# Hybrid decoder block on eight cores: long item first in each head, column-wise 32x32 inversion fed by pair loads, attention values stored token-major

## The chip, the cores and the metric

The kernel runs on the 8 cores of one Trainium2 chip, one program per core. The time is the device time of the slowest core in microseconds. Every core computes the whole sequence's keys, values and delta-rule states for itself and writes two of the sixteen 128-token output tiles; no core talks to another.

## The reference

One layer: `x + RMSNorm_post(Mixer(RMSNorm_pre(x)))`, x of 2048 x 1024 in float32. One projection feeds three causal branches, each 512 wide:

```
A  gated DeltaNet, 4 heads of 128: conv4 + silu on q, k, v; chunked delta rule with a
   unit-lower-triangular solve per chunk; RMS norm; * silu(z)
B  differential attention, 4 heads, two softmax maps of 64 features each, ALiBi:
   p = softmax(s0) - lam * softmax(s1);  o = p @ v;  RMS norm; * silu(z)
C  short conv: b * conv3(c * x_in) * silu(z)
out = (sum over branches of sigmoid(gate_b) * (branch_b @ w_branch_b)) @ w_out
```

## The kernel before

Each float32 product on TensorE is made as three products of a high and a low part (`mm3`), so a block of a projection is 8 x 3 matmuls. Every engine has its program written out by hand; semaphores tie them. Stages, in order:

- **Full projections.** 16 units (`FULL`): k, v of the DeltaNet, then K, V of attention, each 128 features over all 2048 tokens in 4 blocks of 512 (`full_block`). VectorE takes each block out of PSUM (`take_block`). The weights of the next unit are loaded by SP (`load_wide`), their high part is made by ScalarE (`wide_high`), their low part by GpSimd (`wide_low`).
- **Beats.** The last 8 units (K and V) are 32 beats of one block each. In beats 2 to 17, PE also turns the keys of one chunk c (128 tokens, 4 heads) and makes its Gram product; ScalarE copies the turned keys (`ktok`) and makes the decays; VectorE multiplies both to the lower triangle (`chunk_low`, tile `dec`). SP's order in a beat: `load_wide` at the first beat of a unit, `load_gram` (kT of chunk c+1; then, after a wait for the landing of the low block of chunk c-3, `dec` of c+1), `load_blocks`, `store_ktok`, `store_low`.
- **Inversion.** In the beats VectorE also inverts the 32x32 diagonal blocks of 8 chunks at a time, 128 of them side by side, one per partition (`inverse_rows`): for row i a product with i x i elements, then a sum over the last axis. Even and odd columns go as two halves, so there are 61 products and 61 sums per batch. Batch 0 runs in beats 13 to 18, batch 1 in 20 to 27. The blocks come from DRAM by `load_blocks`, four DMAs of 1024 rows of 128 bytes.
- **V beats.** Beats 16 to 31 compute attention's values, features on partitions. VectorE writes them to `stage`, ScalarE's queue stores them to `v_saved` (head, feature, token), 2 KB per partition.
- **Chunk loop.** 16 steps of the delta rule (`load_chunk`), filled with "own" blocks: projections of only the core's 256 tokens (`own_block`, `load_own`; SP loads weights four blocks ahead).
- **Attention.** 8 items, two per head: an item is one 128-token tile of queries against 8 or 16 key tiles. In iteration j: `scores(j+1)` on PE, alibi and maximum on VectorE (`biased`), exp on ScalarE, the second map scaled by GpSimd (`second_map`), both maps joined by VectorE (`combine`), turned by PE (`turn_probs`), multiplied with the values (`weigh(j-1)`). At the first item of each head PE also turns the 16 tiles of the head's values (`turn_values`), ScalarE copies them to `v_rows`. Own blocks fill the iterations; three score banks.
- **Merge.** 24 units of branch times gate, then the output projection.

Of the kernel before, what the change touches and what calls it, by code (L numbers as in the profile page):

```python
# [28 lines left out]
P = 128  # L29
# [68 lines left out]
BEATS = [(u, rb) for u in range(BEAT_UNIT, len(FULL)) for rb in range(RB)]  # L98
DECS = 4
BATCH = 8  # L100
GRAM_FROM = 2
INV_FROM, INV_BEATS = (13, 20), (6, 8)
# [57 lines left out]
def inverse_groups(groups):  # L160

    cost = [0.4 + 2e-3 * i * i for i in range(SUB)]
    whole, out, so_far = sum(cost[1:]), [[] for _ in range(groups)], 0.0
    for i in range(1, SUB):
        out[min(groups - 1, int(so_far / whole * groups))].append(i)
        so_far += cost[i]
    return out
# [7 lines left out]

def item_blocks(j):
    return OWN_SLOTS[j % OWN_TILES] + 1
# [6 lines left out]
def turns_to_values(h):  # L184

    return (h + 1) * RB + sum(item_groups(j) for j in range(h * OWN_TILES + 1 if h else 0)) + max(0, h - 1)


def turns_to_probs(j):

    return max(1, (j + 1) // OWN_TILES) * RB + sum(item_groups(i) for i in range(j + 1)) + max(0, (j - 1) // OWN_TILES)
# [6 lines left out]
def build(nc, x_pieces, x_own, consts_in, vecs_in, w_full, w_ab_in, w_own, alibi_in, a_log, dt_bias, lam_vecs,  # L198
          norm_post, w_branch, w_out, out):
    with ExitStack() as ctx:  # L200
# [88 lines left out]

        def own_columns(block, slot):  # L290

            end = (slot + 1) * P - slot // (R // P) * R
            return block[:, end - PART:end]
# [67 lines left out]
        v_in = room("v_in", [P, SEQ])  # L361
# [4 lines left out]
        v_rows = room("v_rows", [P, TILES, P])  # L366
# [85 lines left out]
        v_saved = dram("v_saved", (H, P, SEQ))  # L452
# [9 lines left out]
        vec_ld, small_ld = sem("vec_ld"), sem("small_ld")  # L462
        x_ld = sems("x_ld", 2)
# [15 lines left out]
        x_ld_over = [64 + sum(32 if FULL[u][0] == "K" else 16 for u, _ in BEATS[n::RB]) for n in (2, 3)]  # L479
        gate_out = [(s, 0) for s in sems("gate_out", 2)] + list(zip(x_ld, x_ld_over)) + [(small_ld, 80)]  # L480

        def gate_stored(e, n, times):
# [21 lines left out]
                                        "alibi", "alibi_ld", "q_ld", "q_rest_ld", "v_ld")}  # L504
        k_ld = sems("k_ld", 2)
# [20 lines left out]
        def block_stored(n):  # L526

            pairs = [32 if FULL[BEATS[m][0]][0] == "K" else 16 for m in range(n % RB, n + 1, RB)]
# [87 lines left out]
        def _(sp):  # L616
# [79 lines left out]
            def load_values(h):  # L696
                sp.dma_start(v_in[:, :], v_saved[h]).then_inc(A["v_ld"], 16)
# [44 lines left out]
            for n, (u, rb) in enumerate(BEATS):  # L742
                if rb == 0 and u + 1 < len(FULL):
                    load_wide(WIDE.index(u + 1))
# [3 lines left out]
                if c == BATCH + 2:  # L748
                    load_blocks(0)
# [44 lines left out]

            load_own(4)
            load_chunk(0)
# [41 lines left out]
            def load_wb(n):  # L838
                d, b = UNITS[n]
                need(sp, M["mm"], n - WB_SLOTS + 1)  # L840
                if n < FIRST_WBS:

                    sp.wait_ge(A["score"], scores_before(OWN_TILES * (H - 1)))
                    sp.wait_ge(A["turned"], turns_to_values(H - 1))
# [18 lines left out]
            for j in range(-1, ITEMS + 1):  # L863
# [14 lines left out]
                if j == -1:  # L878
                    load_keys(1)
                h, t = j // OWN_TILES, j % OWN_TILES  # L880
                if t == 0 and 0 <= h < H - 1:

                    sp.wait_ge(A["turned"], turns_to_values(h))
# [31 lines left out]
        def _(pool):  # L915
# [32 lines left out]
            for n, (u, rb) in enumerate(BEATS):  # L948
# [10 lines left out]
                if rb == 1 and u + 1 < len(FULL):  # L959
# [44 lines left out]
            def second_map(j):  # L1004

                t, p = j % OWN_TILES, j % 2
# [27 lines left out]
        def _(pe):  # L1034
# [241 lines left out]
            def scores(j, m, groups):  # L1276
# [5 lines left out]
                for g in groups:  # L1282
# [5 lines left out]
                    for part in range(2):  # L1288
                        last = pe.matmul(bank[n % SCORE_BANKS][:, 0:w],  # L1289
                                         q_in[:, h, m, part, t * P:(t + 1) * P].bitcast(F32R),  # L1290
# [24 lines left out]
            def weigh(j, blocks):  # L1315
                h, t = j // OWN_TILES, j % OWN_TILES
                if blocks and blocks[0] == 0:

                    pe.wait_ge(A["turned"], turns[0])
                    if t == 0:  # L1320
# [1065 lines left out]
```

## Time and profile before

| | us |
|---|---|
| median of 3 runs | 863.18 (856.93 to 863.38) |
| the profiled execution | 856.74 |
| its span, slowest core | 854.9 |
| PE busy | 809.3 (95%) |
| VectorE busy | 495.3 (58%) |
| ScalarE busy | 344.4 (40%) |
| GpSimd busy | 360.5 (42%) |

All eight cores lie between 843.4 and 854.9 us. PE is busy nearly everywhere, so the reader looks for the stretches in which it waits, and for those in which its granted clock is below 1. On the time axis: full projections to about 216 us, beats to 423, chunk loop to 645, attention to 785, merge and output to the end. Other engines' idle time counts only where PE waits for them.

### The profile page before, as it was taken

The page shows a single profiled execution, that of the slowest core. Times are in us where ns is not written, and L with a number is a line of the kernel's source. Part 1 is how long each engine was busy: PE and PEld are TensorE (multiplying, and loading weights), DVE is VectorE, ACT ScalarE, POOL GpSimd, SP SyncE. Part 2 cuts the span into 40 slices and gives each one's busy share as a digit, 9 for nine tenths or more (in the row PEclk, how much of TensorE's full clock was granted, in tenths as well). Part 3 has the DMA queues.
Part 4 walks back from the last instruction along what each step waited for, and adds up shares of the span by engine and source line. Part 5 has one row for each costly group of instructions (what it writes and reads, how often), then busy time and mean ns, then how long its engine had stood idle before and what let it go on. Part 6 is the DMA issues. An engine that isn't in the chain of part 4 may idle for free.

```text
span 854.9 us, 13461 instructions; the slowest of 8 cores (843.4 to 854.9 us)
## 1 busy us (share of the span) xinstructions
PE 809.3 (95%) x5077; PEld 705.7 (83%) x5077; DVE 495.3 (58%) x910; ACT 344.4 (40%) x671; POOL 360.5 (42%) x221
## 2 busy tenths in 40 slices
PE   4999999999998989999989999999999699999997
PEld 3677888888887867888879999999999588989885
DVE  4893958655421249869563236464534466664883
ACT  5771212111455644400223342543234546556651
POOL 3781101111333424111356656665755646545610
PEclk9999999999999998999999999999999899999999
DMA  6521222223888998461486677866979856916971
GB/s 193 180 99 49 105 93 74 74 74 96 147 201 213 231 235 241 132 194 51 150 245 187 189 199 204 270 186 170 241 180 253 213 153 181 245 61 201 278 254 50
DMA packets 114192, 145.17 MB, mean 170 GB/s; under 512 B 32272, under 2 KB 80592, under 8 KB 110800
## 3 DMA queue, kind: packets, MB, share of 16 engines
q1 hardware_dynamic: 105984, 123.31, 52.1%
q10 hardware_dynamic: 8144, 21.01, 7.6%
q8 instruction: 41, 0.67, 0.3%
q14 instruction: 23, 0.19, 0.1%
HBM read 107.55 MB, written 36.73 MB: 169 GB/s over the span
## 4 chain that ended last, share of the span: by engine, by line
PE 73%; DMA 13%; DVE 7%; SPq 3%; issue 2%; ACT 2%; POOL 0%; DVEq 0%; ACTq 0%
PE bank L1037 18%; PE bank L1038 17%; PE bank L1039 17%; PE bank L1043 9%; DMA low_all<-dec 7%; DVE s_buf L1841 2%; DMA stage<-x_pieces 2%; DMA k_in<-k_parts 2%; PE bank L1289 2%; PE bank L1077 1%; DVE xT_lo L1841 1%; PE bank L1327 1%; PE bank L1312 1%; DVE inv_prod L1838 1%; PE bank L1264 1%
## 5 line engine op out<-in xcount | busy, mean ns | idle before, releaser
L917 POOL TENSOR_TENSOR w_r<-w_slot,w_r 128x1024 fp32r<-128x1024 f32 x68 | 170.4, 2506 | 223.1 <-ACT w_r L1430 220.4
L1037 PE MATMUL bank<-xT_hi,w_r 128*128 128x512 f32 x512 | 206.3, 403 | 11.4 <-DVE xT_lo L1841 9.7
L1038 PE MATMUL bank<-xT_lo,w_r 128*128 128x512 f32 x512 | 201.4, 393 | 0.0
L1039 PE MATMUL bank<-xT_hi,w_r 128*128 128x512 f32 x512 | 201.3, 393 | 0.0
L1430 ACT ACTIVATE w_r<-w_slot 128x1024 fp32r<-128x1024 f32 (+1 forms) x74 | 74.6, 1029 | 152.4 <-DMA w_slot<-w_full 79.8
L1037 PE MATMUL bank<-xo_hi,w_r 128*128 128x256 f32 (+1 forms) x448 | 132.2, 295 | 1.6 <-POOL w_r L917 1.6
L1038 PE MATMUL bank<-xo_lo,w_r 128*128 128x256 f32 (+1 forms) x448 | 127.1, 284 | 0.0
L1039 PE MATMUL bank<-xo_hi,w_r 128*128 128x256 f32 (+1 forms) x448 | 126.8, 283 | 0.0
L1037 PEld LDWEIGHTS bank<-xT_hi,w_r 128*128 128x128 f32 x512 | 97.8, 191 | 35.0 <-DVE xT_lo L1841 12.0
L1038 PEld LDWEIGHTS bank<-xT_lo,w_r 128*128 128x128 f32 x512 | 97.7, 191 | 20.5 <-issue 1.0
L1039 PEld LDWEIGHTS bank<-xT_hi,w_r 128*128 128x128 f32 x512 | 97.4, 190 | 20.9
L1037 PEld LDWEIGHTS bank<-xo_hi,w_r 128*128 128x128 f32 x448 | 85.4, 191 | 3.8 <-POOL w_r L917 2.0
L1038 PEld LDWEIGHTS bank<-xo_lo,w_r 128*128 128x128 f32 x448 | 85.4, 191 | 0.9 <-issue 0.5
L1039 PEld LDWEIGHTS bank<-xo_hi,w_r 128*128 128x128 f32 x448 | 85.3, 190 | 0.0
L1841 DVE SCALAR_TENSOR_TENSOR stage<-raw,vec,stage 128x2048 f32<-128x2048 f32 x24 | 66.6, 2777 | 0.9
L917 POOL TENSOR_TENSOR raw<-raw,stage 128x512 fp32r<-128x512 f32 x16 | 17.6, 1101 | 80.8 <-ACT stage L1430 80.8
L1838 DVE TENSOR_TENSOR inv_prod<-inv_Tt,inv_L 128x2 f32<-128x2 f32 (+45 forms) x122 | 44.2, 402 | 8.0 <-DMA inv_L<-low_all 7.9
L1838 DVE TENSOR_TENSOR state<-state_d,bank 128x512 f32<-128x512 f32 x14 | 9.6, 688 | 64.6 <-PE bank L1043 64.6
L917 POOL TENSOR_TENSOR pairM<-low,consts 128x512 f32<-128x512 f32 x16 | 21.0, 1311 | 61.3 <-DMA ktok<-ktok_all 61.3
L1841 DVE SCALAR_TENSOR_TENSOR xT_lo<-stage,vec,xT_hi 128x512 fp32r<-128x512 f32 x32 | 42.2, 1372 | 2.8 <-ACT xT_hi L1430 2.8
L1838 DVE TENSOR_TENSOR raw<-bank,rs_pre 128x512 f32<-128x512 f32 x36 | 23.8, 684 | 32.1 <-PE bank L1039 29.8
L2210 DVE CUSTOM_DVE_ANT_0 s_buf<-bank,alibi 128x512 f32<-128x512 f32 x48 | 30.9, 684 | 19.7 <-PE bank L1289 19.6
(229 smaller groups left out, 1432.5 us busy)
## 6 DMA issues: line engine op xcount, KB each, us to landing
w_slot<-w_own SPq DMA_DIRECT2D x56, 512.0 KB, 5.1
kv_saved<-stage ACTq DMA_DIRECT2D x8, 1024.0 KB, 4.1
k_in<-k_parts SPq DMA_DIRECT2D x8, 1024.0 KB, 10.0
w_slot<-w_full SPq DMA_DIRECT2D x14, 512.0 KB, 4.2
stage<-x_pieces SPq DMA_DIRECT2D x6, 1024.0 KB, 5.7
wb_raw<-w_branch SPq DMA_DIRECT2D x24, 256.0 KB, 4.6
kT<-kv_saved SPq DMA_DIRECT2D x16, 256.0 KB, 6.6
dec<-cum_rows SPq DMA_DIRECT2D x16, 256.0 KB, 5.6
```

Source lines behind the costliest of these rows:

```text
L917: return pool.tensor_tensor(out_, a, b, op)
L1037: pe.matmul(dst, lhs[0], rhs[0], start=first, stop=False)
L1038: pe.matmul(dst, lhs[0], rhs[1], start=False, stop=False)
L1039: return pe.matmul(dst, lhs[1], rhs[0], start=False, stop=last)
L1043: last = pe.matmul(dst[:, h * P:(h + 1) * P], lhs[:, h, :], rhs[:, h, :], start=True, stop=True)
L1077: last = pe.matmul(bank[AB_BANK + rb][0:4 * H, :], w_ab[:, k, :], x[:, k, rb * R:(rb + 1) * R], start=start, stop=stop)
L1264: last = pe.matmul(bank[2][0:HALF, h * HALF:(h + 1) * HALF], T11[:, h, :], Z2[:, h, :], start=True, stop=True)
L1289: last = pe.matmul(bank[n % SCORE_BANKS][:, 0:w], q_in[:, h, m, part, t * P:(t + 1) * P].bitcast(F32R), k_in[h % 2][:, m, g * R:g * R + w] ...
L1430: return act.activation(out_, in_, func, **kw)
L1838: return dve.tensor_tensor(out_, a, b, op)
L1841: return dve.scalar_tensor_tensor(out_, a, s, b, op0, op1)
L2210: dve.tensor_tensor_reduce(s_buf[p][:, m, g * R:g * R + w], bank[n % SCORE_BANKS][:, 0:w], alibi[t][:, g * R:g * R + w], 1.0, -3e38, ALU.a ...
```

## The change

Five things:

1. The order of the two items of a head is reversed (`item_tile`): the one with sixteen key tiles comes first.
2. `inverse_rows` works by columns: for column j, one product of (j+1) x (31-j) elements and one subtraction in place, still in two halves. The first batch's blocks come in pairs of chunks (`load_block_pair`, in the iterations c = 4, 6, 8, 10 of SP), four DMAs of 256 rows each. The two batches run in beats 14 to 19 and 21 to 27.
3. In the V beats VectorE writes the block to `v_turn_in` and turns it in 32x32 blocks into `stage`; `v_saved` is (head, token, feature), stored by four DMAs per beat in rows of 32 features. A head's values are then loaded as they are needed, into two buffers; `turn_values` and `take_values` are gone.
4. In SP, `load_wide` moves behind `load_gram`; `wide_high` and `wide_low` move from rb 1 to rb 2.
5. `load_chunk(0)` moves ahead of `load_own(4)`; `load_keys(1)` moves from the start of attention to the last own weights of the chunk loop.

```diff
-INV_FROM, INV_BEATS = (13, 20), (6, 8)
+INV_FROM, INV_BEATS = (14, 21), (6, 7)
+PAIR = 2
...
+def item_tile(j):
+
+    return OWN_TILES - 1 - j % OWN_TILES
...
             def load_values(h):
-                sp.dma_start(v_in[:, :], v_saved[h]).then_inc(A["v_ld"], 16)
+                need(sp, A["pv"], OWN_TILES * (h - 1))
+                sp.dma_start(v_rows[h % 2][:, :, :], v_saved[h].rearrange("(t p) f -> p t f", p=P)).then_inc(v_ld[h % 2][0], 16)
...
+            def load_block_pair(c):
+
+                for n in range(2):
+                    sp.wait_ge(low_st[n], 16 * (c + PAIR) // 2)
+                for s in range(SUBS):
+                    at, first = slice(s * SUB, (s + 1) * SUB), (s * BATCH + c) * H
+                    sp.dma_start(inv_L[first:first + PAIR * H, :, :], low_all[c:c + PAIR, :, at, at].rearrange(
+                        "c h i j -> (c h) i j")).then_inc(C["inv_ld"], 16)
...
             for n, (u, rb) in enumerate(BEATS):
-                if rb == 0 and u + 1 < len(FULL):
-                    load_wide(WIDE.index(u + 1))
                 c = n - GRAM_FROM
                 if 0 < c + 1 < TILES:
                     load_gram(c + 1)
-                if c == BATCH + 2:
-                    load_blocks(0)
+                if rb == 0 and u + 1 < len(FULL):
+                    load_wide(WIDE.index(u + 1))
+                if PAIR + 2 <= c <= BATCH + 2 and (c - 2) % PAIR == 0:
+                    load_block_pair(c - 2 - PAIR)
...
+            load_chunk(0)
             load_own(4)
-            load_chunk(0)
...
+                    if c == TILES and o == CHUNK_OWNS[c][2]:
+                        load_keys(1, [0])
+                    if c == TILES and o == CHUNK_OWNS[c][3]:
+                        load_keys(1, [1])
...
-                if rb == 1 and u + 1 < len(FULL):
+                if rb == 2 and u + 1 < len(FULL):
                     wide_low(WIDE.index(u + 1))
...
-            def turn_values(h, groups):
-                pe.wait_ge(A["v_ld"], 16 * (h + 1))
-                for g in groups:
-                    dst = turn_bank()
-                    for k in range(R // P):
-                        at = (g * (R // P) + k) * P
-                        last = pe.transpose(dst[:, k * P:(k + 1) * P], v_in[:, at:at + P], ident)
-                    last.then_inc(A["turn"], 1)
...
-                    act.dma_start(v_saved[h, :, cols], stage[0][:, cols]).then_inc(store_by[n % RB][0], 16)
+                    act.wait_ge(v_turned, vec_over + V_BEATS.index(n) + 1)
+                    for s in range(SUBS):
+                        rows = slice(s * SUB, (s + 1) * SUB)
+                        act.dma_start(v_saved[h, cols, rows].rearrange("(b r) f -> r b f", r=SUB),
+                                      stage[0][rows, cols].rearrange("r (b f) -> r b f", f=SUB)).then_inc(store_by[n % RB][0], 16)
...
+                if kind == "V":
+                    dve.wait_ge(evac, n + 1)
+                    dve.transpose(stage[0][:, cols], v_turn_in[:, :]).then_inc(v_turned, 1)
...
-                        inverse_step(half, tt(prods[half], inv_Tt[:, half:i:2, 0:i],
-                                              inv_L[:, i:i + 1, 0:i].to_broadcast([P, n, i]), ALU.mult))
+                        inverse_step(half, tt(prods[half], inv_Tt[:, half:j + 1:2, j:j + 1].to_broadcast([P, n, rest]),
+                                              inv_L[:, j + 1:SUB, j:j + 1].rearrange("p i o -> p o i").to_broadcast(
+                                                  [P, n, rest]), ALU.mult))
                     for half in halves:
                         dve.wait_ge(C["inv_step"], inv_last[half])
-                        inverse_step(half, dve.tensor_reduce(inv_Tt[:, half:i:2, i:i + 1], prods[half], AX.X, ALU.add,
-                                                             negate=True))
+                        below = inv_Tt[:, half:j + 1:2, j + 1:SUB]
+                        inverse_step(half, tt(below, below, prods[half], ALU.subtract))
```

## Rows read from the trace of the kernel before

**Rows 1.** The cores: span and mean granted TensorE clock.
```profile
core 6: 854.9 us, clock 0.985
```
**Rows 2.** Stretches: length, busy (xcount) of PE, PEld, DVE, ACT, POOL; PEclk, DMA share, GB/s.
```profile
280.00:300.00 20.00, 20.00 (x100) 17.13 (x99) 4.50 (x11) 12.65 (x49) 9.02 (x7) 0.93 0.94 236
...
320.00:340.00 20.00, 18.13 (x81) 15.16 (x81) 19.97 (x56) 8.88 (x37) 9.11 (x7) 0.83 0.86 233
...
680.00:700.00 20.00, 17.03 (x119) 15.98 (x120) 8.70 (x23) 7.48 (x11) 11.26 (x6) 0.86 0.53 169
```
**Rows 3.** Waits of PE, 200 to 440 us: us in total, times, longest.
```profile
PE bank L1130 <- DMA kT<-kv_saved: 5.8, 4, 2.9
PE bank L1043 <- DVE dec L1838: 4.1, 2, 2.2
```
**Rows 4.** SP's queue in order of time: start, us, DMAs issued.
```profile
267.74 0.56 SPq L619 DMA_DIRECT2D w_slot<-w_full  x1
...
302.97 6.03 SPq L725 DMA_DIRECT2D inv_L<-low_all  x4
...
428.96 4.11 SPq L792 DMA_DIRECT2D Ts<-diag  x4
...
456.68 1.80 SPq L792 DMA_DIRECT2D Ts<-diag  x4
```
**Rows 5.** Waits of SP's queue, 236 to 330 us.
```profile
SPq L210 <- DMA low_all<-dec: 56.0, 11, 8.2
```
**Rows 6.** Timeline of GpSimd and of PE after beat 7.
```profile
261.52 1.09 POOL L917 TENSOR_TENSOR raw<-raw,stage 128x512 fp32r<-128x512 f32 x1 [3.02 <-ACT stage L1430]
...
261.91 1.06 PE L1043 MATMUL bank<-kT 128*128 128x128 f32 x8
```
**Rows 7.** Costliest groups of VectorE, 305 to 423 us: busy, mean ns, idle before.
```profile
L1838 DVE TENSOR_TENSOR inv_prod<-inv_Tt,inv_L 128x2 f32<-128x2 f32 (+45 forms) x122 | 44.2, 402 | 8.0 <-DMA inv_L<-low_all 7.9
L2026 DVE TENSOR_REDUCE inv_Tt<-inv_prod 128x1 f32<-128x2 f32 (+45 forms) x122 | 34.5, 324 | 0.1
```
**Rows 8.** Timelines of VectorE, GpSimd and ScalarE in the beats.
```profile
320.07 2.57 DVE L1838 TENSOR_TENSOR inv_prod<-inv_Tt,inv_L 128x91 f32<-128x91 f32 x2
...
320.14 2.40 POOL L917 TENSOR_TENSOR w_r<-w_slot,w_r 128x1024 fp32r<-128x1024 f32 x1
...
349.06 1.04 ACT L1430 ACTIVATE w_r<-w_slot 128x1024 fp32r<-128x1024 f32 x1
...
358.68 2.14 ACT L1430 ACTIVATE inv_prod<-inv_Tt 128x1024 f32<-128x1024 f32 x1 [1.48 <-DVEq L2030]
```
**Rows 9.** DMA, 367.5 to 370.2 us, packets, MB, share; VectorE between two V beats.
```profile
q1 hardware_dynamic: 1632, 0.21, 64.6%
...
417.35 0.69 DVE L1838 TENSOR_TENSOR stage<-bank,rs_pre 128x512 f32<-128x512 f32 x1 [4.75 <-PE bank L1039]
```
**Rows 10.** Waits of PE, 640 to 790 us.
```profile
PE bank L1289 <- DMA k_in<-k_parts: 6.0, 1, 6.0
...
PE bank L1312 <- DVE s_buf L1841: 1.4, 4, 0.6
```
**Rows 11.** The chain that ended last, in order of time: start, us, what.
```profile
663.46 0.87 PE bank L1301 x8
...
668.23 14.31 DMA k_in<-k_parts
```
**Rows 12.** SP's queue at the end of the chunk loop.
```profile
654.86 0.33 SPq L671 DMA_DIRECT2D w_slot<-w_own  x1
...
667.60 1.24 SPq L693 DMA_DIRECT2D k_in<-k_parts  x2
```
**Rows 13.** VectorE's combine of sixteen tiles, two of four.
```profile
744.25 4.46 DVE L1841 SCALAR_TENSOR_TENSOR s_buf<-s_buf,att_small 128x2048 f32<-128x2048 f32 x1
...
770.68 2.35 DVE L1841 SCALAR_TENSOR_TENSOR s_buf<-s_buf,att_small 128x2048 f32<-128x2048 f32 x1 [0.80 <-POOL s_buf L1014]
```
**Rows 14.** PE, 436 to 450 us.
```profile
441.58 1.16 PE L1043 MATMUL bank<-Z,Ts 128*128 128x128 f32 x8 [2.00 <-ACT Z L1430]
```

More of the change, by code:

```diff
@@ L98 @@
 BEATS = [(u, rb) for u in range(BEAT_UNIT, len(FULL)) for rb in range(RB)]
+V_BEATS = [n for n, (u, _) in enumerate(BEATS) if FULL[u][0] == "V"]
+STORES = {"K": 16 * 2, "V": 16 * SUBS}
 DECS = 4
@@ L160, in inverse_groups @@
 def inverse_groups(groups):
-    cost = [0.4 + 2e-3 * i * i for i in range(SUB)]
-    whole, out, so_far = sum(cost[1:]), [[] for _ in range(groups)], 0.0
-    for i in range(1, SUB):
+    cost = [0.6 + 2e-3 * (SUB - 1 - i) * (i + 1) for i in range(SUB - 1)]
+    whole, out, so_far = sum(cost), [[] for _ in range(groups)], 0.0
+    for i in range(SUB - 1):
         out[min(groups - 1, int(so_far / whole * groups))].append(i)
@@ L360, in build @@
         V_AT = room.at
-        v_in = room("v_in", [P, SEQ])
+        v_rows = [room("v_rows0", [P, TILES, P])]
         K1_AT = room.at
@@ L365, in build @@
         VR_AT = room.at
-        v_rows = room("v_rows", [P, TILES, P])
+        v_rows.append(room("v_rows1", [P, TILES, P]))
         S_AT = room.at
@@ L451, in build @@
         k_parts = dram("k_parts", (2, H, P, SEQ))
-        v_saved = dram("v_saved", (H, P, SEQ))
+        v_saved = dram("v_saved", (H, SEQ, P))
         cum_rows = dram("cum_rows", (TILES, H, P))
@@ L462, in build @@
         vec_ld, small_ld = sem("vec_ld"), sem("small_ld")
+        v_turned, vec_over = vec_ld, 16
         x_ld = sems("x_ld", 2)
@@ L478, in build @@
         qa_done, qa_st = sem("qa_done"), sems("qa_st", 2)
-        x_ld_over = [64 + sum(32 if FULL[u][0] == "K" else 16 for u, _ in BEATS[n::RB]) for n in (2, 3)]
+        x_ld_over = [64 + sum(STORES[FULL[u][0]] for u, _ in BEATS[n::RB]) for n in (2, 3)]
         gate_out = [(s, 0) for s in sems("gate_out", 2)] + list(zip(x_ld, x_ld_over)) + [(small_ld, 80)]
@@ L526, in block_stored @@
         def block_stored(n):
-            pairs = [32 if FULL[BEATS[m][0]][0] == "K" else 16 for m in range(n % RB, n + 1, RB)]
+            pairs = [STORES[FULL[BEATS[m][0]][0]] for m in range(n % RB, n + 1, RB)]
             return store_by[n % RB][0], store_by[n % RB][1] + sum(pairs)
@@ L1348, in _ @@
             pe.wait_ge(Q["rs"], 2 * OWN_TILES)
-            turn_values(0, early)
             for o in owns[1:]:
                 own_block(o)
-            turn_values(0, late)
             for j in range(ITEMS + 1):
@@ L1373, in _ @@
                     turn_probs(j, late)
-                if t == 0 and 0 < h < H:
-                    own_part(owns[1], range(KT // 2))
-                    turn_values(h, early)
-                    own_part(owns[1], range(KT // 2, KT))
-                    turn_values(h, late)
-                else:
-                    for o in owns[1:]:
-                        own_block(o)
+                for o in owns[1:]:
+                    own_block(o)
                 if t == 0 and h:
@@ L1710, in turned @@
                   ).then_inc(A["turned"], 1)
-            def take_values(h, groups):
-                need(act, A["pv"], OWN_TILES * h)
-                for g in groups:
-                    turned(v_rows[:, g * (R // P):(g + 1) * (R // P), :])
             def exps(j, m):
@@ L1756, in _ @@
             early, late = range(RB // 2), range(RB // 2, RB)
-            for m, groups in enumerate((early, late)):
+            for m in range(MAPS):
                 exps(0, m)
-                take_values(0, groups)
             for j in range(ITEMS + 1):
@@ L1780, in _ @@
                         y_high(b)
-                if t == 0 and 0 < h < H:
-                    take_values(h, early)
                 if t == 0 and h:
                     head_squares(h - 1)
-                if t == 0 and 0 < h < H:
-                    take_values(h, late)
                 if t == 0 and h:
@@ L1873, in take_block @@
                     block_free(dve, BEATS.index((u, rb)))
-                    dst = stage[slot(u)][:, cols]
+                    need(dve, v_turned, vec_over + V_BEATS.index(BEATS.index((u, rb))))
+                    dst = v_turn_in[:, :]
                 else:
```

44 lines of the change are left out of this document (22 added, 22 removed).

## The prediction

> **What bounds the kernel now.** I read the cores first: the slowest one has 854.9 us at a granted clock of 0.985 [rows 1]. The chain on the page runs mostly over TensorE (PE), so only stretches in which PE waits or is throttled are worth anything, plus PE work that goes away. The table by stretches [rows 2] shows where: around 280 to 340 us, in the "beats" (32 PE blocks of the last 8 projections, with one Gram product per beat in between), and around 680 us, early in attention. The waits of PE in the beats are 5.8 us on the load of kT and 4.1 us on DVE's `dec` product [rows 3]. Behind the throttled stretches stand these waits: in 320 to 340 the clock is 0.83, so 0.17 x 20 = 3.4 us are lost beside the waits, in 280 to 300 it is 1.4 us. Then I read SP's own waits: 56 us of them, 11 times, for the landing of `low_all` [rows 5]. SP may load `dec` for chunk c+1 only when the low block of chunk c-3 has landed, so in beats 4 to 15 a round trip of the queue, not PE, paces the loads; the four inversion loads stand in it once with 6.03 us [rows 4]. In attention PE waits 6.0 us once for k_in of head 1 [rows 10], whose two transfers SP issues at 667.6 us [rows 12] and which land 14.31 us after 668.23 [rows 11]; clock 0.86 follows, 0.14 x 20 = 2.8 us [rows 2].
>
> **Values stored token-major.** PE loses 64 turns of v_in: 8 take 0.87 us on the chain [rows 11], so 64 take 7.0 us, in a stretch where PE is the bound: **-7.0**. ScalarE's 16 copies go too, off the path. What stands behind the removed turns loses cover. A sixteen-tile item must pass exp, GpSimd's scaling and DVE's combine before PE turns its probabilities; combine took 2.35 us clear and 4.46 us where GpSimd's weight pass began with it [rows 13]. The 1.7 us of turns per head was part of what PE did meanwhile. The loss lies between 0 and 4.46 - 2.35 = 2.1 us for each of three heads. PE waits for combine today four times, 1.4 us in sum [rows 10], so combine ends about when PE comes, and half of the 1.7 us of cover is missed; I take 0.8: **+2.4**.
> On the other side DVE gets 16 transposes of 128x512 in the V beats. No row shows one. The nearest row is the 128x512 product ahead of it, 0.69 us [rows 9]; bounds half and twice that, and I take 0.65, 10 us in all, beside PE. The V store becomes four DMAs of 512 packets of 128 B per beat. The inversion loads are such packets: 1632 of them held 64.6% of 16 engines for 2.7 us [rows 9], 17 ns each. 2048 x 17 ns / 16 = 2.2 us of the 5.44 us that a V beat lasts (0.69 busy and 4.75 idle on DVE between two blocks [rows 9]; 24 products, so 0.227 us each). Cost 0; the stores may run four beats late before DVE waits for a free stage. Their issue keeps ScalarE's queue 1.3 to 4 us per beat (four DMAs of 256 packets took 1.80 and 4.11 us [rows 4]), and its copies there have slack, save the last.
> The page "DMA: Bandwidth & Descriptors" of the Trainium skill (Specifications) says that transfers under 512 B are read, modified and written. As an estimate from that page, the store would take about twice the time of the load row, 4.4 us per beat, and still hide. No row here shows a write of 128 B to DRAM.
>
> **Column-wise inversion.** Row i made i x i products and summed them; column j makes (j+1)(31-j) products and subtracts them in place. Elements per batch and pass: 10416 before, 5456 after; the number of instructions stays 61 + 61. Both batches took 44.2 us of products and 34.5 us of sums [rows 7], 39 us per batch. The sums fit 61 x 0.1 us + 10416 x 1.04 ns = 16.9 us, so after it is 2 x (6.1 + 5.7) = 23.6 us per batch: 16 us less. The operand from inv_L now steps 32 elements. ScalarE's read with that step took 2.14 us where an unstepped one of the same size took 1.04 [rows 8]; if DVE pays likewise, a batch is 29 us, 10 less. Either way DVE, which is full between 320 and 340 us, gets room, and part of the 91-element product's 2.57 us, held beside GpSimd's 2.40 us pass [rows 8], becomes harmless. So PE's 4.1 us on `dec` and the 3.4 us of clock behind it go: **-7.5**.
> On ScalarE's 2.14 us: the page "SBUF — State Buffer" of the Trainium skill (Door 1, the note on cachelines) says that strides past 16 B pay. The trace agrees for ScalarE; no row shows a stepped DVE product of this size. With the rule DVE has 29 us per batch, without it 23.6; the sum for PE is the same.
>
> **Pair loads, and the order in SP.** One load of 4 x 1024 packets in beat 12 becomes four of 4 x 256 in beats 6, 8, 10, 12. It removes a stall of 6.03 us and puts four of 1.80 to 4.11 us [rows 4], the times of the four T loads of as many packets, into the same round trip, before `ktok` and `low` are stored: +7.2 to +16.4 against -6.0 for SP. Part is given back, as `dec` drains from the queue meanwhile. The wide weights now go behind kT and dec: kT no longer waits behind 512 KB (issued at 267.74 [rows 4], just ahead of the kT for which PE waited 2.9 of the 5.8 us), but the next low store does. And the low pass of these weights moves one beat later, from rb 1 to rb 2. In beat 6 GpSimd would start it after its k_low at 261.52 + 1.09 and need 2.4 us, 265.0 to 266; PE is through with beat 7 and its Gram product at 261.91 + 1.06 = 263.0 [rows 6], so it stands 2 to 3 us. This overlaps the wait for kT in the same beat. I take it that the kT waits change place rather than vanish, and cost 2.5 us more: **+2.5**. The bounds are wide: -7.2 (5.8 of waits and the 1.4 of clock gone with them) and +12.
>
> **Order in attention.** load_keys(1) is issued behind the last two own weights of the chunk loop (about 655 and 659 us, after 654.86 [rows 12]) instead of at 667.6. PE needs it at 676.6 = 682.6 - 6.0; with the observed 14.31 us it lands at 673: **-6.0 and -2.8** of clock. The queue is fullest just there, so it may be some us late: bound +3. Item 0 has sixteen tiles now: eight score groups through three banks, for each of which DVE needs about what its 128x512 product takes, 0.69 us [rows 9], where PE needs two products, 0.45, and a chain of long exp, scale and combine before the first turns. Bounds 0 and 4.5; I take **+2.2**. The last item is short, which shortens the tail before the merge by at most 2 us, as PE has other blocks there: **-1.0**.
>
> **load_chunk(0) ahead of load_own(4).** The chunk is issued at about 423 instead of 426; load_own(4) then waits behind its eight DMAs until about 430, and own block 4 starts some 2 us late. Against it, the weights of own 5 are issued earlier, as own 4's wait no longer holds the chunk, and PE's 2.00 us before the Z product, where ScalarE stood behind that weight, goes [rows 14]. Sum **0**, bounds -2 and +3.
>
> **Sum.** -7.0 + 2.4 - 7.5 + 2.5 - 6.0 - 2.8 + 2.2 - 1.0 = -17.2. The profiled execution took 856.7 us (span 854.9 and 1.8 around it): 839.5. The median of the three runs is 6.5 us above it, so 846.
>
> **Rivals.** (a) The forecast, 840 to 852: 0.5. (b) SP is freed in full: the kT waits and clock vanish (-7.2 instead of +2.5) and no cover is lost: 846 - 9.7 - 2.4 = 834. For it speaks that w_full stood in front of the worst kT; against it that 11 landings of low_all still pace SP. 0.17. (c) The beats give back what attention wins: each pair costs 4.1 us and the late low pass stalls PE at three unit starts: +12 instead of +2.5, 855 to 858, no measurable change. Speaks for it that nothing shortens the round trip itself. 0.24. (d) The 128 B stores are the slow side. Place: DMA engines in the V beats. From 5.44 x 16 / 2048 = 42 ns per packet, 2.5 times the load row, stores pile up; at 60 ns by 2.3 us per beat, 36 us at the end, of which four beats (22 us) are slack: +14, and the own weights stand behind what is left of them, the same 14 us less some 4 that two blocks in hand cover: +10, so 846 + 24 = 870. Against it: packets of 512 B are written today at rates like those of reads. 0.09. The page "DMA: Bandwidth & Descriptors" of the Trainium skill (Specifications, minimum for line rate) speaks for (d).
>
> **How the numbers follow.** The time of (a) is 846. The range 831 to 861 takes in (a), (b) and most of (c), leaving out (d) and its neighbours. About 1% (8.6 us) is what a measurement of this kernel can tell from no change. Faster by more: (a), (b) and a small part of (c), 0.72; within: most of (c), 0.18; slower: (d) and the worst of (c), 0.10.
>
> **What would show it.** Right: no transposes of v_in, PE in attention some 15 us shorter, k_in wait under 2 us, PE's wait for `dec` under 1 us, 61 + 61 inversion instructions per batch in 24 to 29 us. Wrong: PE waiting for weights (GpSimd's w_r) at beats 8, 12 or 16 for over 3 us each; kT waits over 8 us in sum; v_saved landings over 10 us; PE clock still 0.83 near 330 us.

## The result and the profile after

| | before | after |
|---|---|---|
| median of three executions, us | 863.2 | 880.2 |
| profiled execution, us | 856.7 | 880.2 |
| span, slowest core; mean of eight | 854.9; 848.6 | 878.4; 870.8 |

The changed kernel is slower: the ratio is 1.022, 95% interval 1.013 to 1.032, about 19 us. The forecast was 846. Executions in which a whole die ran at a lower clock, or which took over 1.5% longer than the fastest of their kernel, are left out; the profile of e3_inverse_stored_first is one of the latter, so its waits are not in the table of the experiments.

Where the time came in is seen by three marks, averaged over the eight cores of each profiled execution: VectorE's last scaling of a beat block, TensorE's (PE's) first score matmul, its first merge matmul. Before they lie at 420.1, 655.0 and 781.6 us, after at 437.0, 672.7 and 803.0. So the beats gave +16.9, own blocks and chunk loop +0.8, the attention +3.7, the rest +0.8. I had expected -5.0 in the beats and -12.2 in the attention. (The profile of before lies at the low end: in later executions on four chips its eight cores had 849.9 to 852.4 us on average, so a few us of these differences are the profile's.)

The slowest core in the view of [rows 1]:
```profile
core 4: 878.4 us, clock 0.976
```
Its stretches in the columns of [rows 2], with 400 to 420 added:
```profile
280.00:300.00 20.00, 14.78 (x62) 12.07 (x63) 3.73 (x9) 9.14 (x34) 6.16 (x6) 0.83 0.81 231
320.00:340.00 20.00, 16.96 (x86) 13.62 (x84) 17.14 (x57) 12.38 (x49) 10.16 (x7) 1.00 0.77 225
400.00:420.00 20.00, 10.32 (x40) 8.10 (x39) 19.90 (x72) 1.06 (x1) 2.56 (x1) 0.75 0.34 52
680.00:700.00 20.00, 12.25 (x72) 9.32 (x71) 10.09 (x28) 8.28 (x9) 10.88 (x5) 0.83 0.96 260
```
The clock near 330 us is back at 1.00, as forecast. But 280 to 300 is worse than in [rows 2], and 400 to 420 has PE busy for half of it. Before, the same stretch (core 6) was full:
```profile
400.00:420.00 20.00, 20.00 (x90) 16.57 (x89) 14.29 (x25) 4.14 (x3) 4.79 (x2) 1.00 0.42 144
```

Waits of PE, 200 to 440 us, then 640 to 790, against [rows 3, 10]:
```profile
PE bank L1055 <- POOL w_r L935: 15.1, 4, 9.7
PE bank L1061 <- DVE dec L1832: 6.6, 5, 2.1
PE bank L1148 <- ACT bank L1431: 3.5, 2, 3.3
...
PE bank L1307 <- DMA k_in<-k_parts: 6.2, 2, 3.5
PE bank L1321 <- DVE s_buf L1835: 5.3, 4, 4.6
PE bank L1307 <- DVE att_small L2210: 5.2, 2, 4.8
```
The kT waits are gone, and the wait for k_in of head 1 too. In their place stand GpSimd's weights, ScalarE's bank, item 0's chain, and k_in of heads 2 and 3.

**The 9.7 us at 404.** SP stores inversion batch 0; VectorE's timeline; ScalarE's queue and engine; GpSimd:
```profile
375.99 0.66 SPq L746 DMA_DIRECT2D diag<-inv_Tt  x1
376.69 0.67 SPq L749 DMA_DIRECT2D diag<-inv_prod  x1
...
389.44 0.91 DVE L2002 MEMSET inv_Tt<- 128x1024 f32 x1 [15.04 <-DMA diag<-inv_prod]
394.14 0.69 DVE L1832 TENSOR_TENSOR v_turn_in<-bank,rs_pre 128x512 f32<-128x512 f32 x1
394.86 0.71 DVE L1880 STREAM_TRANSPOSE stage<-v_turn_in 128x512 f32<-128x512 f32 x1
...
395.69 17.20 ACTq L1546 DMA_DIRECT2D v_saved<-stage  x16
412.99 1.06 ACT L1431 ACTIVATE w_r<-w_slot 128x1024 fp32r<-128x1024 f32 x1 [30.52 <-DMA v_saved<-stage]
...
414.12 2.56 POOL L935 TENSOR_TENSOR w_r<-w_slot,w_r 128x1024 fp32r<-128x1024 f32 x1 [29.21 <-ACT w_r L1431]
```
Read it backwards. PE wants weights that GpSimd finishes at 416.7; they wait for ScalarE's cast at 412.99; ScalarE is held by the value stores of four beats, as each waits for VectorE's transpose; VectorE is a backlog behind, because it stood 15.0 us for the store of batch 0. SP issued that store behind the four loads of batch 1 and three of weights: with INV_FROM at 14 and six beats, batch 0 is turned and stored in beat 20 where it was in 19, and so its store comes behind `load_blocks(1)` in the program. The granted clock of the stretch is 0.75, where it was 1.00.

**The pairs at 280.** SP's queue and ScalarE:
```profile
278.45 1.63 SPq L731 DMA_DIRECT2D inv_L<-low_all  x4
280.13 3.32 SPq L719 DMA_DIRECT2D ktok_all<-ktok_a  x1
...
288.66 0.60 ACT L1431 ACTIVATE ktok_a<-bank 128x512 f32<-128x512 f32 x1 [8.25 <-DMA ktok_all<-ktok_a]
```
The store of `ktok_a` stands behind the pair loads, ScalarE waits for it, and PE for ScalarE.

**Inversion.** VectorE, 305 to 435 us, both batches, against [rows 7]:
```profile
L1832 DVE TENSOR_TENSOR inv_prod<-inv_Tt,inv_L 128x110 f32<-128x110 f32 (+35 forms) x122 | 40.2, 370 | 0.3
L1832 DVE TENSOR_TENSOR inv_Tt<-inv_Tt,inv_prod 128x110 f32<-128x110 f32 (+35 forms) x122 | 25.2, 248 | 0.1
L1880 DVE STREAM_TRANSPOSE stage<-v_turn_in 128x512 f32<-128x512 f32 x14 | 10.0, 712 | 0.5
```
That is 32.7 us per batch, not 23.6 or 29, from 39.4: a gain of 6.7.

**Attention.** Two pieces of the chain that ended last:
```profile
676.49 13.57 DMA w_slot<-w_own
690.08 1.07 ACT w_r L1431
691.22 2.35 POOL w_r L935
693.57 1.87 POOL alibi L1028
695.59 1.98 POOL s_buf L1032
697.60 4.43 DVE s_buf L1835
...
720.87 0.97 PE bank L1307 x4
721.91 14.96 DMA k_in<-k_parts
```
An own weight takes 13.57 us to land (5.5 is the median of the 56); item 0's chain stands behind it in GpSimd's program. k_in(2) is issued at 721.27, behind a load_own whose slot PE frees at 720.87.

### The profile page after: what moved, and what is told of

Read it like the earlier page. It is cut to its first block, busy times and chain, and to the rows that moved or that the text cites. A ratio compares the mean times of both kernels' runs of the same rounds, so it can differ in the third digit from the quotient of the medians.

```text
span 878.4 us, 13403 instructions; the slowest of 8 cores (858.3 to 878.4 us)
## 1 busy us (share of the span) xinstructions
PE 807.7 (92%) x5013; PEld 700.1 (80%) x5013; DVE 503.4 (57%) x926; ACT 337.3 (38%) x655; POOL 362.5 (41%) x221
## 4 chain that ended last, share of the span: by engine, by line
PE 65%; DVE 13%; DMA 12%; issue 4%; ACT 3%; SPq 2%; POOL 1%; ACTq 0%; DVEq 0%; POOLq 0%
PE bank L1055 15%; PE bank L1057 15%; PE bank L1056 15%; PE bank L1061 10%; DMA k_in<-k_parts 3%; DVE inv_prod L1832 3%; DMA ktok_all<-ktok_a 3%; DVE s_buf L1835 2%; DMA low_all<-dec 2%; PE bank L1095 2%; DMA w_slot<-w_own 2%; PE bank L1307 1%; DMA diag<-inv_prod 1%; DVE gated L1832 1%; DVE inv_Tt L1832 1%
## 5 line engine op out<-in xcount | busy, mean ns | idle before, releaser
L1057 PE MATMUL bank<-xo_hi,w_r 128*128 128x256 f32 (+1 forms) x448 | 126.6, 283 | 0.0
L1307 PE MATMUL bank<-k_in,q_in 128*128 128x512 f32 x96 | 31.1, 448 | 11.4 <-DMA k_in<-k_parts 6.2
## 6 DMA issues: line engine op xcount, KB each, us to landing
k_in<-k_parts SPq DMA_DIRECT2D x8, 1024.0 KB, 11.5
```

The costliest lines, as they stand in the source:

```text
L1057: return pe.matmul(dst, lhs[1], rhs[0], start=False, stop=last)
L1307: last = pe.matmul(bank[n % SCORE_BANKS][:, 0:w], q_in[:, h, m, part, item_tile(j) * P:(item_tile(j) + 1) * P].bitcast(F32R), k_in[h % 2][ ...
```

## The experiments

The ratio is that of the runs to the kernel before on the same chip, with its 95% interval. The waits are PE's, in us, averaged over the eight cores of the profiled execution, in three stretches. The ratio goes by the slowest core, the waits by all eight.

| run | ratio | 216-345 | 345-470 | 640-810 |
|---|---|---|---|---|
| before | 1 | 8.8 | 2.3 | 11.0 |
| after | 1.022 (1.013-1.032) | 12.2 | 12.2 | 17.4 |
| e5_inv_alone | 0.999 (0.996-1.001) | 9.0 | 2.5 | 11.4 |
| f4_inv_pairs_last | 1.002 (0.999-1.004) | 9.9 | 3.0 | 12.3 |
| e6_values_alone | 1.005 (1.002-1.007) | 9.3 | 9.3 | 11.4 |
| e9_long_pieces | 0.998 (0.996-1.001) | 9.1 | 6.8 | 12.2 |
| e10_no_blocks_turned | 1.000 (0.998-1.003) | 8.9 | 6.8 | 11.3 |
| e1_pairs_last | 1.026 (1.019-1.032) | 8.8 | 11.7 | 17.6 |
| e2_wide_early | 1.020 (1.011-1.029) | 10.0 | 6.8 | 16.9 |
| e3_inverse_stored_first | 1.019 (1.012-1.027) | | | |
| e8_beats_mended | 1.007 (1.004-1.009) | 8.8 | 5.0 | 18.5 |
| e4_short_first | 1.014 (1.010-1.017) | 11.5 | 12.0 | 14.3 |
| f1_keys_late | 1.025 (1.020-1.029) | 13.7 | 11.7 | 14.8 |
| f2_keys_early_alone | 1.006 (1.003-1.010) | 9.5 | 2.4 | 14.0 |
| c1_mended_keys_ahead | 1.006 (1.003-1.009) | 8.5 | 4.8 | 15.6 |
| c2_mended_short | 1.006 (1.002-1.009) | 8.4 | 4.8 | 15.5 |
| f3_mended_keys_late_long | 1.010 (1.007-1.013) | 10.2 | 5.3 | 17.0 |
| c3_mended_short_keys_late | 0.995 (0.992-0.997) | 9.2 | 5.1 | 12.3 |

**The inversion alone**: the new products and updates in the kernel before.
```diff
-  tt(prods[half], inv_Tt[:, half:i:2, 0:i], inv_L[:, i:i + 1, 0:i]...)
+  tt(prods[half], inv_Tt[:, half:j + 1:2, j:j + 1]..., inv_L[:, j + 1:SUB, j:j + 1]...)
...
-  dve.tensor_reduce(inv_Tt[:, half:i:2, i:i + 1], prods[half], AX.X, ALU.add, negate=True)
+  tt(below, below, prods[half], ALU.subtract)
```


> The kernel before with the column-wise inversion alone (one load of the blocks per batch, batches begun in the same beats). Both theories: VectorE's batches shrink from 39 to about 24 us each and TensorE's waits for dec fall, so 854 to 858 us against 863 before. If it is 863, the inversion never bounded the beats and a step of the prediction worth -7.5 us falls.


No difference, so the expectation, which was the same under both theories, missed. PE's wait for `dec` is 4.3 us where it was 5.3 (means of the eight cores). To see whether the burst of block loads in SP was the real cause, they were spread into pairs behind the stores:
```diff
-                if c == BATCH + 2:
-                    load_blocks(0)
...
                     store_low(c - 2)
+                if PAIR + 2 <= c <= BATCH + 2 and (c - 2) % PAIR == 0:
+                    load_block_pair(c - 2 - PAIR)
```


> The kernel before with the column-wise inversion from pair loads that are issued behind their beat's stores. Theory A (SP's burst of four loads, 6.2 us near 301 us, and not VectorE's batches set the loss of the beats at 310 to 345 us): with the burst spread the beats lose less, 3 to 6 us less than the inversion alone, ratio 0.992 to 0.996. Theory B (the loss there is the DMA work itself, whichever beat issues it): ratio 0.997 to 1.001.


No gain either, so theory A falls; B's range is met within the interval, though its cause (DMA work as such) is not shown. VectorE and PE on one core, 300 to 320 and 216 to 345 us:
```profile
DVE inv_prod L1848 <- DMA inv_L<-low_all: 4.3, 1, 4.3
...
PE bank L1053 <- DVE dec L1848: 7.3, 1, 7.3
```
VectorE reaches the first step of batch 0 before the blocks have landed and stands 4.3 us, with the `dec` product behind it. That wait was there before, 3.0 to 5.0 us on the eight cores (the 7.9 us in the last column of [rows 7] are those of both batches), and shorter arithmetic doesn't touch it.

It explains 4.3 of PE's 7.3 us here, and not the later waits: before, PE waits for `dec` three times on most cores (about 2.3, 1.5 and 1.6 us), and ahead of the second and third VectorE works without a pause. What holds it there is seen in e5_inv_alone (core 4), in VectorE, GpSimd and PE:
```profile
316.24 3.51 DVE L1838 TENSOR_TENSOR inv_Tt<-inv_Tt,inv_prod 128x96 f32<-128x96 f32 x2
319.67 1.70 DVE L1838 TENSOR_TENSOR inv_prod<-inv_Tt,inv_L 128x115 f32<-128x115 f32 x2
321.30 0.43 DVE L1838 TENSOR_TENSOR inv_Tt<-inv_Tt,inv_prod 128x115 f32<-128x115 f32 x2
```
```profile
316.01 1.27 POOL L917 TENSOR_TENSOR raw<-raw,stage 128x512 fp32r<-128x512 f32 x1 [10.05 <-ACT stage L1430]
317.24 2.39 POOL L917 TENSOR_TENSOR w_r<-w_slot,w_r 128x1024 fp32r<-128x1024 f32 x1
319.59 1.31 POOL L917 TENSOR_TENSOR dec<-dec,consts 128x512 f32<-128x512 f32 x1
321.78 3.72 POOL L917 TENSOR_TENSOR raw<-raw,stage 128x512 fp32r<-128x512 f32 x1 [0.88 <-ACT stage L1430]
```
```profile
326.25 0.94 PE L1043 MATMUL bank<-kT 128*128 128x128 f32 x6 [2.00 <-DVE dec L1838]
```
A pass is one GpSimd instruction over a tile; a group, below, is what VectorE inverts in one beat. Two updates take 3.51 us beside GpSimd's passes, the next two 0.43. Taken one by one, the three long steps of VectorE (1.16, 2.43 and 1.46 us) each begin within 0.25 us of a pass and end up to 0.25 us behind it. The size of the step doesn't matter: in f4 (core 1) the same three passes meet steps of 30 and 58 elements, which last 1.12, 2.35 and 1.31 us. So a group of 26 steps took 8.3 us in f4 and 4.3 in e5, the next group of 20 took 5.3 and 9.7 (means of the eight cores): some 4 us move with the passes and do not shrink with the elements. PE's `dec` product stands behind the group that is hit. (It goes the other way too: the last GpSimd line is a pass like the first, but VectorE's steps beside it kept their length and the pass took 3.72 us.) No run takes the passes away, so this is read from the timelines alone.

Past these places, PE was full in all of 345 to 425 us on core 4 of the kernel before, so there the shorter inversion had nothing to free.

**The values alone**, everything else as before (row-wise inversion, short item first, late keys); the diff is the value part of the change.


> The kernel before with the value path alone: VectorE turns the values in 32x32 blocks, ScalarE's queue stores them as 128-byte pieces, TensorE's 64 turns of v_in go. Queue-order theory (the loss of the whole change sits in waits of in-order engines behind moved work): 856 to 860 us, as the turns were worth 7 us and little is behind the stores here. Traffic theory (39632 packets of the small stores slow the queues and every transfer beside them): 870 us or more, with value stores landing late and TensorE waiting for w_r by over 5 us between 380 and 420 us.


It lies between the two ranges, 4 us slower. The attention is 6.0 us shorter (120.6 against 126.6 between its two marks), so the turns gave nearly what they were priced at. But from VectorE's scaling of beat 11's block (at 290 us) to the first score matmul it takes 377.5 us for 364.6, and PE waits 7.3 us for w_r in 345 to 470, where it waited 1.3. Two runs split that. In the first the stores have pieces of 2 KB:
```diff
-  act.dma_start(v_saved[h, cols, rows].rearrange("(b r) f -> r b f", r=SUB), ...
+  act.dma_start(v_saved[h, cols, :].rearrange("(q c) f -> q (c f)", q=P)[rows, :], stage[0][rows, cols])
```


> The run with the value path alone (e6_values_alone), with the same four stores per block but in pieces of 2 KB instead of 128 bytes; the values come out in the wrong order in memory, so the attention's result is another. Theory A (VectorE's 16 turns and its backlog make the weights late): the time of e6_values_alone within 2 us, ratio 1.002 to 1.007. Theory B (the 128-byte pieces hold ScalarE's queue and the DMA engines): 4 to 8 us less, ratio 0.994 to 0.999.


In the second VectorE's turns go:
```diff
-                    dst = v_turn_in[:, :]
+                    dst = stage[0][:, cols]
...
-                    dve.transpose(stage[0][:, cols], v_turn_in[:, :]).then_inc(v_turned, 1)
+                    dve.sem_inc(v_turned, 1)
```


> The run with the value path alone (e6_values_alone) without VectorE's 16 turns: the values are scaled straight into the buffer that is stored, so the 32x32 blocks lie unturned and the attention's result is another; the 128-byte stores stay. Theory A: 4 to 8 us less than e6_values_alone, ratio 0.994 to 0.999, TensorE's waits for w_r between 380 and 440 us under 2 us. Theory B: as e6_values_alone within 2 us, ratio 1.002 to 1.007.


Each gives back about the same, 6 and 4 us: e9 is in B's range, e10 between the two, and its waits for w_r are 4.4 us where A wanted under 2. Both causes are there. ScalarE's queue in e6_values_alone, eight value stores of small pieces, and its DMA queue (packets, MB, share):
```profile
361.38 7.96 ACTq L1544 DMA_DIRECT2D v_saved<-stage  x8
```
```profile
q10 hardware_dynamic: 39632, 21.01, 9.2%
```
The same two views of e9_long_pieces:
```profile
362.29 5.15 ACTq L1544 DMA_DIRECT2D v_saved<-stage  x8
```
```profile
q10 hardware_dynamic: 8912, 21.01, 8.0%
```
The small pieces cost in two places. Issue on ScalarE, ahead of the weights' cast, is longer by 0.35 us for each of these eight stores (2.81 / 8), and by 0.16 on average over all 64 (some 40 us in sum where e9 has 30). The whole queue's share of the DMA engines grows from 8.0 to 9.2% of the span, some 10 us of all sixteen: the value stores alone take 27.5 us of them (core 4), where by difference they took about 17. Which of the two costs the 6 us is not separated. The Trainium skill's page "Perfetto Trace Analysis" (What "DMA-bound" means) names both, the DMA engines and the issuing engine's sequencer, as what can bind. The trace agrees for stretches like this one, 8 us of nearly unbroken issue; over the sixteen V beats the queue issues for 40 of some 95 us.

**Three places of the beats, one at a time and together**, in the changed kernel. Pair loads behind the stores:
```diff
-                if PAIR + 2 <= c <= BATCH + 2 and (c - 2) % PAIR == 0:
-                    load_block_pair(c - 2 - PAIR)
...
                     store_low(c - 2)
+                if PAIR + 2 <= c <= BATCH + 2 and (c - 2) % PAIR == 0:
+                    load_block_pair(c - 2 - PAIR)
```


> The changed kernel with each pair load issued behind the two stores of its beat in SP's order, all else as changed. Theory A (the pair loads hold up the stores of ktok_a, ScalarE waits for these, and TensorE for ScalarE): ScalarE's waits for the ktok_all store of 8 us go, TensorE's waits for dec and for the bank that ScalarE empties between 260 and 300 us (3.6 and 3.5 us) go, 5 to 7 us less: 873 to 876 against 880. Theory B (the late wide weights and the late store of inversion batch 0 are the whole loss in the beats): 880, same.


PE's waits in 216 to 345 fall by 3.4 us, those for ScalarE's bank wholly, yet the time of the slowest core doesn't move: B by the time, A by the waits. The wide weights as before (and load_wide ahead of load_gram):
```diff
-                if rb == 2 and u + 1 < len(FULL):
+                if rb == 1 and u + 1 < len(FULL):
```


> The changed kernel with the wide weights loaded ahead of load_gram and cast in beat 1 of each four, as before the change. Theory A: the waits for w_r at the group changes (2.7 and 1.5 us, and about 5 of the 9.7 us near 404) go, 6 to 8 us less: 872 to 875 against 880. Theory B, in which the wait of 9.7 us is only the store of inversion batch 0: 876 to 878.


The w_r waits fall from 11.4 to 4.4 us, as A says; the mean span of the eight cores is 861.1 us over the runs, 11 above before on the same chip; the slowest core shows less of it than the mean does. Batch 0 a beat shorter:
```diff
-INV_FROM, INV_BEATS = (14, 21), (6, 7)
+INV_FROM, INV_BEATS = (14, 21), (5, 7)
```


> The changed kernel with inversion batch 0 spread over 5 beats, so that its store is issued ahead of the loads of batch 1. Theory A: VectorE's wait of 15 us for the store falls by 5 to 8 us, and with it the backlog of its value evacuations and the wait for w_r of 9.7 us by about as much: 874 to 876 against 880. Theory B (the wait for w_r comes from ScalarE's position behind the value stores alone): 879 to 881, with VectorE's wait shorter and TensorE's as long.


3 us less, within the intervals: the time doesn't decide between A and B. Its trace does: on no core does VectorE stand for the store of batch 0 (10.3 to 15.0 us in the changed kernel), and PE's w_r waits past 345 us are 1.2 us where they were 7.5 (cores 0 to 3, granted clock 0.981 and 0.978). B would have left them. All three:


> The changed kernel with three places of the beats mended: the pair loads issued behind the stores of ktok_a and dec in SP's order, the wide weights cast and loaded at the old places (beat 1 of 4, ahead of load_gram), and inversion batch 0 spread over 5 beats instead of 6 so that its store is issued ahead of batch 1's loads. Queue-order theory: the beats get back 10 to 14 us, 868 to 872 us against 882, and TensorE's wait for w_r between 380 and 420 us falls from 10.8 to under 3 us. Traffic theory: the small stores still hold ScalarE's queue, 878 to 884 us.


1.007 for 1.022: 13 us back. The w_r waits past 345 fall from 8.2 to 0.5 us. Singly the three show at most 3 us on the slowest core, but in three or four executions each and within intervals of 6 us to either side and more. The mean span of the eight cores scatters less: it lies 17.5, 11.2 and 14.1 us above before on the same chip for e1, e2 and e3, 4.9 for e8, and some 18 to 20.5 for the changed kernel (870.4, against the 849.9 to 852.4 of before). By it the three take off about 2, 8 and 5 us singly and 14 together. So they roughly add up; that one of them hides another is not shown.

**The attention: item order and early keys.** Short item first in the changed kernel:
```diff
-    return OWN_TILES - 1 - j % OWN_TILES
+    return j % OWN_TILES
```


> The changed kernel with the eight-tile item first in each head again, all else as changed. Queue-order theory: the keys' waits of 3.5 and 2.7 us at heads 2 and 3, the two waits of 4.8 and 4.6 us for item 0's chain and the slower clock behind them go: 866 to 872 us against 882. Traffic theory: the order of the items hardly matters, 878 to 884 us.


7 us back, between the ranges of the two theories, and the k_in waits of heads 2 and 3 fall from 4.9 to 1.2 us. But item 0's chain still costs 6.1 (`att_small`) and 4.8 us (`s_buf`). So load_keys(1) was moved back behind the own loads ahead of item 0, in the changed kernel and, the other way round, early in the kernel before:
```diff
-                    if c == TILES and o == CHUNK_OWNS[c][2]:
-                        load_keys(1, [0])
-                    if c == TILES and o == CHUNK_OWNS[c][3]:
-                        load_keys(1, [1])
...
+                if j == -1:
+                    load_keys(1)
```


> The changed kernel with load_keys(1) back behind the own loads ahead of item 0 and all else as changed. Theory A (the early keys delay the own weights and item 0's chain by themselves): 6 to 9 us less than the changed kernel, ratio 1.012 to 1.016. Theory B (the price of early keys depends on the mended beats): ratio 1.020 to 1.025.

> The kernel before with load_keys(1) early alone. Theory A: the wait for k_in of 6 us turns into waits on item 0's chain of 6 us and more, 0 to 6 us slower, ratio 1.000 to 1.007. Theory B (my prediction's step): the 6 us and the slow clock behind them are gained, ratio 0.990 to 0.993.


Late keys give nothing under the long item (B), early ones cost the kernel before 5 us (A). On the mended beats the four combinations stand clean: short and late 0.995, short and early 1.006, long and late 1.010, long and early 1.007.


> The changed kernel with the three places of the beats mended, the short item first and load_keys(1) where it was. What stays of the change: column-wise inversion from pair loads, values turned by VectorE and stored token-major, load_chunk(0) ahead. If each part is worth what it gave alone (the turns of v_in 6.0 us in the attention, the inversion 1 us) and the value stores cost nothing once the weights are cast ahead of them: 854 to 857 us against 861 before. If the value stores hold ScalarE and DMA whatever stands around them: 861 to 865.

> As the run with the mended beats and the short item first (c3_mended_short_keys_late), but with load_keys(1) early, in the last chunk's own blocks, as the change has it. Theory A (the loads of k_in(1) and of the values take the DMA engines just when the own weights are due, so the wait for k_in comes back as a wait for item 0's chain): no better than with late keys, 2 to 6 us more, ratio to before 0.997 to 1.002. Theory B (my prediction's step: the wait of 6 us for k_in goes and its slow clock too): 5 to 9 us less than with late keys, ratio 0.985 to 0.990.

> The run with mended beats and late keys (c3_mended_short_keys_late), but with the sixteen-tile item first as the change has it. Theory A (the long item's chain stands bare at the head of the attention, and the keys of heads 2 and 3 come late by 3 us each): 4 to 8 us more than with the short item first, ratio 1.000 to 1.004. Theory B (the order costs nothing, as with early keys, where 1.0066 stood against 1.0055): ratio 0.994 to 0.997.


Each edit alone costs against the old pair: early keys 9 us (A had said 2 to 6), the long item 13 us (A had said 4 to 8), both together 10. Why early keys cost, in the timelines of ScalarE and PE of c2 (early):
```profile
676.00 1.06 ACT L1431 ACTIVATE w_r<-w_slot 128x1024 fp32r<-128x1024 f32 x1 [7.95 <-DMA w_slot<-w_own]
681.16 3.78 PE L1307 MATMUL bank<-k_in,q_in 128*128 128x512 f32 x8 [6.06 <-DVE att_small L2210]
```
and in the timeline of ScalarE and the waits of PE (640 to 700 us) of c3 (late):
```profile
673.50 1.06 ACT L1429 ACTIVATE w_r<-w_slot 128x1024 fp32r<-128x1024 f32 x1 [0.80 <-DMA w_slot<-w_own]
```
```profile
PE bank L1305 <- DMA k_in<-k_parts: 5.9, 1, 5.9
```
With early keys the DMA engines' share is 1.04 and 1.03 in 660 to 670 and 670 to 680 us (0.82 and 0.86 with late ones), so 2 MB of keys ahead of the own weights makes these late, and GpSimd has item 0's second map behind them. The 6 us wait for keys became 6.1 us for item 0 and 4.2 us more for its combine.
In f3 the keys of heads 2 and 3 are late again (5.3 us on core 4, longest 2.9). That this is the place of load_keys in SP's order shows where it goes ahead of the own loads, over long items and early keys:
```diff
+                if t == 1 and 0 <= h < H - 2:
+                    sp.wait_ge(A["score"], scores_before(j + 1))
+                    load_keys(h + 2)
                 for o in att_owns(j):
```


> The run with the mended beats, long item first (e8_beats_mended), and in SP's order load_keys(h+2) ahead of the own blocks' stores and loads of its item instead of behind them. Theory A (the sixteen-tile item first makes the two steps between the last score of head h and the first of head h+2 short, and the keys issued behind load_own land too late): the waits for k_in at heads 2 and 3 (2.7 to 3.5 us each) go, the attention falls by 4 to 7 us against e8_beats_mended, ratio near 1.001. Theory B (DMA is the bound there): the waits move, ratio stays at 1.005 to 1.009.


Those waits go from 4.5 us to under 0.2 and the attention between its marks from 129.6 to 126.0, but the slowest core doesn't follow, 1.006 for 1.007: A by the waits, B by the ratio. The mean span lies 2.0 us above before, where e8 had 4.9.

**A version that beats both** came out of it: c3, column-wise inversion from pair loads behind the stores, values turned by VectorE, old places for the wide weights, the item order and the keys: 853.1 us against 857.1 before on the same chip, ratio 0.995 (0.992 to 0.997), at the low edge of what its expectation gave.

## Why the prediction was wrong, step by step

- *Turns of v_in, -7.0*: right; 6.0 measured in e6_values_alone. *Lost cover, +2.4*: too much; PE's waits for the combine rose by 0.5 us there.
- *Transposes and 128 B stores, cost 0 ("its copies there have slack, save the last")*: wrong, and the first failed step. The transpose was sized well (0.71 us for 0.65), and a small packet was overpriced: 13.4 ns on average in e6 (core 4, where the 128-byte loads have 13.1), 1.7 us per beat, where 17 ns and 2.2 us were taken, and the second estimate, 4.4 us per beat, is not borne out. But ScalarE's order had no price: a store that waits for VectorE also holds every cast behind it. 10 us on VectorE cost 4, the small pieces 6.
- *Inversion, -7.5*: wrong in its mechanism. The 4.1 us on `dec` were to go because VectorE has less arithmetic, and a step held beside GpSimd was to become harmless. Alone it gave about 1 us, within the interval, and `dec` still costs 4.3 us for 5.3. VectorE first stands 3 to 5 us for inv_L, and steps that meet GpSimd's passes can last as long as these, whatever their size. Its size was off too: 32.7 us per batch, because products cost 370 ns and updates of the same shapes 248, where 23.6 us means 193 for either. Beside the value path it may be worth something: values with it and mended beats (c3) have 0.995, values without it (e6) 1.005; but c3 also has the pair loads, other beats for the batches and load_chunk(0) ahead, so what gives these 9 us is not shown.
- *Pair loads, SP's order, late low pass, +2.5 (to +12)*: the side and the mechanisms (GpSimd's w_r, stores behind pair loads) were right, the size was not: 13 us for the three places (2.5 was the term, 12 its bound). What I hadn't priced is the largest wait, batch 0's store behind `load_blocks(1)`: I counted what the pairs add to the round trip, not which line a later end of batch 0 moves past which.
- *Early keys, -6.0 and -2.8, bound +3*: wrong in sign. The wait went and a longer one came: +5 in the kernel before, +9 on the mended beats.
- *Item order, +2.2 and -1.0*: too small, and partly for another reason. The long chain of item 0 was foreseen. Not foreseen: the keys of head h+2 are issued when the second item of head h+1 starts its scores, and that item is now the short one, so keys that just landed in time (issued at 698.4, wanted at 715.0 on core 4 before) have 12 us instead of 16.5 and need some 15. With late keys it costs 13 us.
- *load_chunk(0) ahead, 0*: own blocks and chunk loop took 235.7 us for 234.9, within the bounds. In all eleven kernels that have this edit PE waits 2.2 to 3.6 us for VectorE's `q_raw` in 345 to 470 us, where it waits 0 to 1.0 in the others; the wait for Z that was to go did, from 1.0 to 0.2. It was not tried by itself, so that it is the cause of the `q_raw` waits is likely and not shown.

None of the rivals had this cause. (c) put the pair loads, SP's order and the late low pass at +12 and was near there (13), but with the -7.5 of the inversion it had the beats at +4.5, where they gave +16.9, and it left the attention its gain.

## What to carry to other kernels

Before pricing a shorter computation as relief, ask what the engine does at the moment others wait for it: waiting for a load, being held beside another engine and computing look alike from PE's side. For a moved DMA, list what stands behind it in its queue and what else needs the DMA engines then; where they are full (shares of 1.03 and 1.04 here), an earlier load only chooses who is late. And edits that lean on the same slack aren't additive: the long item costs 13 us with late keys and about 1 with early ones. Where single edits are small against the scatter of the slowest core, compare the mean span of all cores before saying that one of them shows nothing.

## What the runs showed that I had not expected

- A value store in 128-byte pieces takes ScalarE's queue 0.16 us longer on average than one in 2 KB pieces, 0.35 in a crowded stretch; sixteen times the packets (32768 for 2048) take about 1.6 times the DMA engines' time.
- A step that VectorE begins beside a pass of GpSimd can last as long as the pass, 2.43 us for an update that takes about 0.25 otherwise, and a pass of 1.27 us can take 3.72 beside VectorE's steps.
- VectorE's products with an operand stepped by 32 elements are dearer than unstepped ones of the same size. At 120 elements, before (core 6), then after (core 4):
```profile
L1838 DVE TENSOR_TENSOR inv_prod<-inv_Tt,inv_L 128x120 f32<-128x120 f32 x2 | 0.5, 270 | 0.0
...
L1832 DVE TENSOR_TENSOR inv_prod<-inv_Tt,inv_L 128x120 f32<-128x120 f32 x10 | 3.4, 371 | 0.0
L1832 DVE TENSOR_TENSOR inv_Tt<-inv_Tt,inv_prod 128x120 f32<-128x120 f32 x10 | 2.4, 279 | 0.0
```
The Trainium skill's page "SBUF — State Buffer" (Door 1, the note on cachelines) says that such steps pay; the trace agrees for VectorE too: 371 ns where unstepped ones took 270.
